# GpSimd multiplies half of the residual's features by the inverse root, between transfers of the projection

### What is the reference?

```python
def layer_out(h, o_sb, o_cm, p, ...):
    o = jnp.concatenate([rmsnorm(o_sb, g_out_sb), rmsnorm(o_cm, g_out_cm)], axis=-1)
    h = h + o @ w_out
    f = rmsnorm(h, g_ffn)             # h * rsqrt(mean(h*h) + eps) * g_ffn
    h = h + (jax.nn.silu(f @ w_gate) * (f @ w_up)) @ w_down
    h = h + jax.nn.sigmoid(rmsnorm(h, g_ple) @ w_ple_gate) * (p @ w_ple_proj)
    return h
```

### Which lines change?

The four multiplications of the second half of the features (`quad(1, 1, g)` and `quad(1, 0, g)`) move from VectorE to GpSimd, which does two of them ahead of the transfer of tile 4 and two ahead of that of tile 8. A new semaphore `rest_scaled` tells VectorE and ScalarE of them, and the counts of `op_built` are smaller by what moved.

```diff
@@ GpSimd
             for n in range(KT):
+                if n in (4, 8):
+                    half_t = 1 if n == 4 else 0
+                    pool.wait_ge(root_done, 4)
+                    pool.wait_ge(f_done, KT)
+                    for g in range(2):
+                        x = quad(1, half_t, g)
+                        r = h_r[:, half_t * HALF:(half_t + 1) * HALF].unsqueeze(1).to_broadcast([P, 4, HALF])
+                        pool.tensor_tensor(x, x, r, ALU.mult).then_inc(rest_scaled, 1)
                 pool.wait_ge(proj_taken, n + 1)
                 pool.dma_start(proj_dram[:, n, :], proj_stage[:, n % STAGES, :]).then_inc(proj_out[n % STAGES], 16)
@@ ScalarE
-            def high_op(i, g, src, built_at):
+            def high_op(i, g, src, built_at, scaled_at=None):
+                if scaled_at is not None:
+                    act.wait_ge(rest_scaled, scaled_at + g + 1)
                 act.wait_ge(op_built, built_at + g + 1)
                 act.activation(ops[i][0][:, 4 * g:4 * g + 4, :], src, ACT.Copy).then_inc(op_hi_done, 1)
...
-                high_op(3, g, quad(1, 0, g), 10)
+                high_op(3, g, quad(1, 0, g), 0, 2)
...
-                high_op(5, g, quad(1, 1, g), 6)
+                high_op(5, g, quad(1, 1, g), 0, 0)
@@ VectorE
-            def combine_op(dst, x, scale, other, after):
+            def combine_op(dst, x, scale, other, after, scaled=None):
+                if scaled is not None:
+                    dve.wait_ge(rest_scaled, scaled)
                 dve.wait_ge(op_built, after)
...
             low_pair(first, 0)
-            dve.wait_ge(f_done, KT)
-            for g in range(2):
-                scale_op(1, 1, g)
             for g in range(2):
                 low_op(1, g, quad(0, 0, g))
             for g in range(2):
-                combine_op(quad(0, 0, g), quad(0, 0, g), -1.0, quad(1, 1, g), 7 + g)
+                combine_op(quad(0, 0, g), quad(0, 0, g), -1.0, quad(1, 1, g), 5 + g, g + 1)
...
             begin(first, 3)
             for g in range(2):
-                scale_op(1, 0, g)
-            for g in range(2):
-                combine_op(quad(0, 1, g), quad(1, 1, g), 1.0, quad(0, 1, g), 7 + g)
+                combine_op(quad(0, 1, g), quad(1, 1, g), 1.0, quad(0, 1, g), 5 + g, g + 1)
...
-                combine_op(quad(1, 0, g), quad(0, 0, g), -1.0, quad(1, 0, g), 11 + g)
+                combine_op(quad(1, 0, g), quad(0, 0, g), -1.0, quad(1, 0, g), 7 + g, g + 3)
```

More of the change, by code:

```diff
@@ L540, in build @@
         y_out = sem("y_out")
+        rest_scaled = sem("rest_scaled")
         chunk_out = sem("chunk_out")
@@ L1365, in _ @@
             take_proj(13)
-            high_op(2, 0, quad(0, 0, 0), 8)
+            high_op(2, 0, quad(0, 0, 0), 6)
             take_proj(14)
-            high_op(2, 1, quad(0, 0, 1), 8)
+            high_op(2, 1, quad(0, 0, 1), 6)
             take_proj(15)
@@ L1380, in _ @@
             for g in range(2):
-                high_op(3, g, quad(1, 0, g), 10)
+                high_op(3, g, quad(1, 0, g), 0, 2)
             for g in range(2):
-                high_op(4, g, quad(0, 1, g), 12)
+                high_op(4, g, quad(0, 1, g), 8)
             for i in range(STAGES):
@@ L1394, in _ @@
             for g in range(2):
-                high_op(6, g, quad(1, 0, g), 14)
+                high_op(6, g, quad(1, 0, g), 10)
             for item in ITEMS[:-1]:
```

### What does the profiler show before the change?

How to read it: one execution, slowest core, us unless ns; L and a number is a source line. 1 busy time by engine, 2 the same in 40 slices (tenths; PEclk the granted TensorE clock), 3 DMA queues, 4 the chain that set the end, 5 groups by cost and what they waited for, 6 DMA issues and landing times.

```text
span 2358.7 us, 47817 instructions
## 1 busy us (share of the span) xinstructions
PE 2334.9 (99%) x19984; PEld 2314.0 (98%) x19984; DVE 1759.8 (75%) x2191; ACT 1154.8 (49%) x1695; POOL 397.3 (17%) x398
## 2 busy tenths in 40 slices
PE   8999999999999989999999999999999999999999
PEld 8999999999999989999999999999999999999999
DVE  6378887895665698888888787878788888876333
ACT  6444444445433555555555555555546464645221
POOL 1001221111102300203030303030303030313000
PEclk9999999999999999999999999999999999999999
DMA  6255677665334523839393939393938383786223
GB/s 227 94 190 194 247 256 253 234 234 198 135 108 135 189 95 109 186 112 193 107 191 108 198 108 193 104 198 102 194 101 189 117 179 119 178 190 235 90 90 109
DMA packets 135737, 382.64 MB, mean 162 GB/s; under 512 B 14042, under 2 KB 58458, under 8 KB 126818
## 3 DMA queue, kind: packets, MB, share of 16 engines
q1 hardware_dynamic: 72594, 285.16, 34.9%
q0 software_dynamic: 62640, 94.28, 20.9%
q10 hardware_dynamic: 288, 0.14, 0.0%
HBM read 309.18 MB, written 73.55 MB: 162 GB/s over the span
## 4 chain that ended last, share of the span: by engine, by line
PE 96%; DVE 3%; ACT 1%; DMA 0%; issue 0%; SPq 0%; DVEq 0%
PE out_ps L2037 26%; PE tok_mix L2329 16%; PE pair_ps L2329 13%; PE out_ps L2402 10%; PE out_ps L2313 9%; PE out_ps L2329 8%; PE pair_ps L2402 5%; PE tok_mix L2402 2%; PE out_ps L2203 1%; DVE op_lo L1934 1%; PE out_ps L2494 0%; PE tok_mix L2188 0%; DVE f L1922 0%; DVE f L1927 0%; DMA h<-x_t 0%; DVE w_lo L1731 0%
## 5 line engine op out<-in xcount | busy, mean ns | idle before, releaser
L2037 PE MATMUL out_ps<-x_hi,w_hi 128*128 128x260 f32 x1760 | 364.9, 289 | 9.6 <-DVE w_lo L1582 7.9
L1216 ACT ACTIVATE w_hi<-w_sum 128x1024 fp32r<-128x1024 f32 (+1 forms) x252 | 215.4, 855 | 308.2 <-DVE w_sum L1743 200.8
L2037 PE MATMUL out_ps<-x_lo,w_hi 128*128 128x260 f32 x1760 | 354.9, 283 | 0.0
L2037 PE MATMUL out_ps<-x_hi,w_lo 128*128 128x260 f32 x1760 | 354.9, 283 | 0.0
L1216 ACT ACTIVATE w_hi<-w_raw 128x1024 fp32r<-128x1024 f32 (+1 forms) x306 | 261.5, 866 | 135.7 <-PE out_ps L2313 102.1
L1731 DVE TENSOR_TENSOR w_lo<-w_sum,w_hi 128x1024 fp32r<-128x1024 f32 (+1 forms) x252 | 244.3, 969 | 111.5 <-ACT w_hi L1216 110.9
L915 POOL DMA_DIRECT2D h_dram<-staging x110 | 152.8, 1567 | 916.5 <-DVE staging L1892 898.5
L2329 PE MATMUL tok_mix<-op_hi,w_lo 128*128 128x260 f32 x1056 | 298.1, 282 | 0.0
L2329 PE MATMUL tok_mix<-op_lo,w_hi 128*128 128x260 f32 x1056 | 297.5, 282 | 0.0
L2329 PE MATMUL tok_mix<-op_hi,w_hi 128*128 128x260 f32 x1056 | 297.1, 281 | 0.3 <-DVE w_lo L1731 0.3
L2037 PEld LDWEIGHTS out_ps<-x_hi,w_hi 128*128 128x128 f32 x1760 | 271.9, 189 | 16.6 <-issue 13.4
(11 more groups left out here) (356 smaller groups left out, 6074.6 us busy)
## 6 DMA issues: line engine op xcount, KB each, us to landing
w_raw<-w_units SPq DMA_DIRECT2D x239, 512.0 KB, 4.1
w_raw<-w_units SPq DMA_DIRECT2D x57, 1024.0 KB, 5.0
w_fifth<-w_units SPq DMA_DIRECT2D x58, 512.0 KB, 3.6
h_dram<-staging POOLq DMA_DIRECT2D x110, 260.0 KB, 7.0
k_ring<-cache_k SPq DMA_DIRECT2D x53, 512.0 KB, 5.1
v_ring<-cache_v POOLq DMA_DIRECT2D x43, 512.0 KB, 5.2
h_dram<-part POOLq DMA_DIRECT2D x50, 260.0 KB, 6.8
acc<-cache_v POOLq DMA_DIRECT2D x21, 512.0 KB, 5.5
```

Source lines behind the costliest of these rows:

```text
L1216: act.activation(dst, src, ACT.Copy).then_inc(hi_done, 1)
L2037: mm = pe.matmul(in_ps(t)[:, a, :], w[:, u % 2, cols], x[:, a * HALF:(a + 1) * HALF], start=first and n == 0, stop=last and n == len(terms ...
```

### How long did it take before?

| | |
|---|---|
| time, median of 3 runs | 2360.94 us (2360.11 to 2361.43) |
| the profiled execution: its own time, its span | 2360.3 us, 2358.7 us |
| busy over the span: TensorE, VectorE, ScalarE, GpSimd | 99%, 75%, 49%, 17% |
| 815 to 830 us: busy of TensorE, VectorE, ScalarE, GpSimd | 15.00, 14.97, 11.06, 3.66 us |
| 830 to 850 us: the same | 13.98, 20.00, 12.26, 0.00 us |
| granted TensorE clock, 815 to 830 and 830 to 850 us | 1.00 and 0.83 |
| ScalarE copies tiles 8 and 12 of the projection at | 812.53 and 817.88 us |
| 850 to 870 us: busy TensorE, granted clock | 20.00 us, 1.00 |

### What happened to the run time?

Change in run time: +0.33%.

The kernel with the change took 2368.11 us (median of 6 runs, 2365.42 to 2369.39), the kernel before 2360.44 us (6 runs, 2358.90 to 2361.43): a ratio of 1.0033, interval 1.0023 to 1.0043, so 7.7 us slower. The profiled execution took 2365.42 us with a span of 2363.8 us. It is the fastest of the six. Its inverse root happens to be ready 2.6 us earlier than in the profile of before (VectorE's first multiply by it starts at 799.8 us and not at 802.4 us). In the stretch that the change touches, times are therefore best counted from that multiply. Counted so, the ninth product of the feed-forward, by which TensorE no longer waits in either kernel, starts at 59.80 us and not at 52.05 us: 7.75 us late, as much as the medians differ.

What follows compares the result with a forecast made beforehand. VectorE and ScalarE feed TensorE: feed-forward 9 to 14 us late, less 2.3 us saved, leaves 6 to 12 us; with slow clock added and shorter waits deducted, +9 us was taken: 2370 us, range 2364.5 to 2377.

Steps and rivals of the forecast that it cites:

- VectorE's chain bounds the start of the feed-forward, and the change takes 4.6 us off it: VectorE, busy without a gap from 802 to 850 us, feeds TensorE; four multiplies of 1.23 us leave it, 4.6 us.
- The upper bound that the prediction set: Most the change could give back: TensorE's 6.0 us idle from 830 to 850 us, plus about half of 5.6 us.
- GpSimd's multiply of 1040 elements takes 2.6 to 3.8 us: Each moved multiply on GpSimd, estimated from its additions of 520 elements at 1.31 to 1.90 us: 2.6 to 3.8 us.
- the sum: Timing of GpSimd's first two multiplies ahead of transfer 4: start at 811.7 us, end at 817 to 819 us.
- Transfer 4 comes behind the multiplies, lands 2.8 us after it is issued, and TensorE stops: GpSimd's queue: transfer 4, before at 807.03 us, lands at about 820 to 822; ScalarE took tile 8 at 812.53.
- Tile 12: ScalarE takes it after transfer 8 lands, at 827 to 832 us against 817.9 us before.
- The first product of the feed-forward: On TensorE, held up by the late projection tiles: starts 9 to 14 us late.
- TensorE stops twice: TensorE, with two tile buffers, stops twice for late projection transfers; the feed-forward starts 9 to 14 us late.
- Only the second pair of savings shortens the chain behind the stall: VectorE waits for op_hi from ScalarE's queue too, so only 2.3 us of its 4.6 us shortens the chain to product 4.

### Why was the prediction right, and what it left out?

The measured outcome is 7.7 us slower, 2368.11 us against a forecast of 2370 us (2364.5 to 2377). The main cause on the path of the measured kernel is the one forecast: GpSimd's multiplies stand ahead of transfers 4 and 8 of the projection, and the late transfer 4 stops ScalarE and TensorE for 8.3 us. Holding those transfers by idle waits, with no multiply moved, cost 8.2 us. But it is not the only cause that is enough: with the transfers issued by SyncE, so that none is held, the change still cost 4.2 us against the same kernel without it, because a multiply on GpSimd and an instruction of VectorE with two inputs from SBUF (all that were slowed here have two) exclude each other: beside GpSimd's multiplies such an instruction took 3.35 to 3.48 us and not 1.23 us. The two losses overlap, so that taking one away uncovers the other.

- *VectorE's chain bounds the start of the feed-forward, and the change takes 4.6 us off it.* Right in kind. With the four multiplies left out altogether the kernel was 3.0 us faster (interval of the ratio 0.9977 to 0.9996). The upper bound that the prediction set, 6.0 us of idle time and about half of 5.6 us of slow clock, was far above that: in that run TensorE still waited ahead of the fifth product, and that product took 5.44 us against the 2.88 us of the next. The slow clock had moved and not gone.
- *GpSimd's multiply of 1040 elements takes 2.6 to 3.8 us.* Both ends were too narrow: 2.37 us with VectorE idle, 4.40 us when started beside it. The first two together took 6.7 us, inside the 5.2 to 7.6 us that the sum used, so the sum held, in part by luck: two multiplies alone would take 4.7 us, and the 2.0 us above that are GpSimd's wait for VectorE. They lie on the path through transfer 4, so sharing has a part in the held transfer too.
- *Transfer 4 comes behind the multiplies, lands 2.8 us after it is issued, and TensorE stops.* Right. Transfer 4 was issued 16.1 us after VectorE's first multiply by the root, where before it was 4.6 us; it landed in 2.35 us, and tile 8 was taken 8.4 us late (18.5 against 10.1 us after that multiply). Tile 12 came 10.6 us late (forecast 9 to 14). The first product of the feed-forward began at 829.99 us, 30.2 us after the multiply, against 19.6 us before (822.04 us): 10.6 us late (forecast 9 to 14).
- *TensorE stops twice.* Wrong. It stopped once for 8.3 us. Behind it the granted clock was 0.50, 23 matmuls in 5 us against 43 at the full clock, and at that pace the remaining tiles came late enough for transfer 8 to cost no second long wait.
- *Only the second pair of savings shortens the chain behind the stall.* Right: the first pair would have been done within VectorE's wait of 8.5 us. VectorE was 9.1 us late ahead of the second pair and 6.8 us late behind it, and then it waited 0.4 us for ScalarE. The fourth product was 7.3 us late (39.8 against 32.5 us after VectorE's first multiply by the root), and the fifth too (46.7 against 39.4 us); the whole kernel lost 7.7 us.
- *Left out: VectorE slows beside GpSimd.* The prediction put at nothing what GpSimd's multiplies cost VectorE. In the kernel with the change this shows in a single instruction (4.05 us in place of 1.24 us), because VectorE was idle for 8.5 us, waiting for ScalarE, while GpSimd did most of its work. Where VectorE had work it shows in full. With the transfers on SyncE four VectorE instructions took 13.1 us and not 4.7; with the multiplies moved four tiles later they took 14.7 us. With dummy multiplies of the same size, no transfer held and nothing saved, the kernel was 8.8 us slower.

The parts can be counted on VectorE. With the transfers on SyncE its instructions took 8.4 us more and 4.6 us were saved, 3.8 us in all, and 4.2 us were measured. With the dummy multiplies they took 8.7 us more and nothing was saved; 8.8 us were measured. The times on record carry intervals of two to three us to either side, so such sums are no closer than that.

What stays open is whether the change with free transfers (1.0013 to 1.0036) is really faster than the change as made (1.0023 to 1.0043), since the intervals overlap; and a placement of the multiplies where neither loss arises was not tried.

The Trainium skill states the exclusion as a rule: in "SBUF — State Buffer", section "SBUF: two separate sides", the port pair that VectorE and GpSimd share is an exclusive lock, held for the whole instruction, and a VectorE instruction with two SBUF inputs contends for it with a GpSimd instruction that reads SBUF. The runs agree: 3.35 to 3.48 us for an instruction of VectorE is one multiply of GpSimd alone, 2.37 us, and 1.0 to 1.1 us of its own.

### What carries over to other kernels?

Before work moves to an idle engine, read what that engine already does for others in the stretch: in this kernel an issue of 0.54 us stood behind two multiplies of 6.7 us and what they waited for, and went out 11.5 us late. Then ask whether the two engines can really run side by side. Moving a VectorE instruction with two SBUF inputs to GpSimd took 1.2 us off VectorE and put about 2.1 us on each of the neighbours it overlapped. And leave the work out once before moving it: that run showed a prize of 3.0 us, while the change as made lost 7.7 us.

### What did the runs show of the hardware?

- GpSimd and VectorE do not split the time evenly at once. In the run with the dummy multiplies VectorE's two-input instructions followed each other without a gap, and it kept its 1.15 us steps: eight of them that started after GpSimd's multiply passed it, and the multiply took 12.49 us. After the first gap, of 0.04 us, VectorE's instructions took 3.35 to 3.48 us and GpSimd's 3.4 us, until GpSimd was through.
- They do not always take turns. In the kernel with the change the VectorE instruction of 4.05 us began at 819.95 us beside a multiply of GpSimd and got through only after the next one too. With the multiplies four tiles later one took 6.99 us, longer than both multiplies beside it (4.76 us together). What decides who is next stays open.
- The same GpSimd multiply thus took 2.37, 3.4, 4.40 or 12.49 us, by what VectorE did beside it.
- After 8.3 us without work (the stop in the kernel with the change) TensorE's granted clock was 0.50, the lower of its two levels, and stayed there until about 824 us, for some 5 us of busy time. A wait of 4.10 us in the kernel before was also followed by a granted clock of 0.50 (835 to 839 us), one of 0.9 us in the kernel with the change was not (1.00 from 840 to 845 us). In "TensorE: Matmul & The Clock Gate", section "What's actually happening", the Trainium skill says that the throttled state is the default and activity releases it, and these rows agree.
